# Attention spread between the tiles of a projection, q/k norm on token partitions, and a two-expert gather in an unrolled expert loop

## The chip, the cores and the metric

The kernel runs on one core of one Trainium2 chip. The metric is the device time of one execution in microseconds (us), as the median of several runs. The core's engines each follow their own instruction order and meet at semaphores: PE (TensorE, matrix multiplies into eight PSUM banks called `ps`), ACT (ScalarE), DVE (VectorE), POOL (GpSimd) and SP, which here only issues the loads of the weights.

## The reference, cut to what matters

The model has two layers over 256 latent tokens and 256 context tokens of width 1024, all in float32. The change lies in the second (odd) layer and in the expert stage behind it:

```python
p = modulate(x, norm1, sh1, sc1) @ w_in                 # q (8 heads), k, v (2 heads), short conv
q = axial_rope(rms_norm(q, q_norm), rows, cols)         # per head of 64 channels
k = axial_rope(rms_norm(k, k_norm), rows, cols)         # context keys: normed, not rotated
y_att = window_attention(q, k, v, kc, vc, sink)         # one softmax: window, context, sink
y_sc = gate_b * short_conv(gate_c * hx, conv_w)
x = x + g1 * (concat([y_att, y_sc]) @ w_out)
h = modulate(x, norm2, sh2, sc2)
top_val, top_idx = lax.top_k(h @ router_w + router_b, 2)
for e in range(8):
    out = out + combine[..., e:e+1] * swiglu(h, wg[e], wu[e], wd[e])   # hidden width 3584
x = x + g2 * out
```

## The kernel before

All weights stream from HBM in blocks of 128 x 2048 floats (1 MB), through a ring of six buffers `raw`, in one order that is fixed when the kernel is built (`_sequence`). SP issues a load as soon as the buffer six places earlier in that order is free (`load`, L465). A block of ordinary weights is split into two parts by ACT (`whi`, a rounded copy, L1049) and DVE (`wlo`, the rest, L1396), in a ring of three buffers, and the buffer in `raw` is free when DVE is done. Each product is then made of three matmuls (`three`, L509 to L511): high by high, high by low, low by high. Blocks of the adaptive norm's weights (`ada` in the first layer, `oda` in the second) aren't split: PE reads them from `raw` in `modulation` (L527), four matmuls a block, each into its own 32 output columns of the array, and their buffer is free when PE has read them.

In the odd layer, `oin` blocks hold the input projection: 18 column tiles of 128 channels. Tiles 0 and 1 are k and v, 2 to 5 are q, and from 6 on three kinds alternate: the gate (copied by ACT into `gcs`), hx (multiplied and convolved by DVE into `gcv`), and the second gate (multiplied by DVE into `ysc`). Tiles rotate through four PSUM banks. Between tiles 4 and 12 PE issues the q/k norm: a matmul of the squares with a block matrix that leaves the mean of each head on all of its channels (`qk_square`, L810), ACT takes the root over 128 x 512 values, DVE the reciprocal over as many (L1654) and the product (L1656), and a matmul rotates (`qk_rotate`, L818). Keys are laid into `kpad`, zero in the other head's 64 rows, values into `vpad`, zero in the other head's 64 columns.

Behind the last tile stands attention: `scores(g)` (L862) for four heads of one block of 128 queries, each 128 x 512; ACT and DVE scale and mask (`context_scores`, `maxima`), ACT takes exponentials, DVE normalizes (`probabilities`), PE transposes 128 x 128 pieces (L875), ACT copies them into `pt`, and PE multiplies by the values (L882). The eight last `oda` blocks (`modulation`) stand between the first scores and the transposes. Then come the output projection (`project_out`), the norm, the router, and the loop over experts.

In a round of that loop (`round_of`, 42 blocks) the 128 tokens of an expert are first picked out by a matmul with a one-hot matrix `hot` (`gather`, L936): 8 row tiles x 4 matmuls of 128 columns, written in two halves for the round that follows. The result is split into `ghi` and `glo`. Seven chunks of 512 channels go through gate and up (`chunk_in`, L968 to L970), a transpose and the down product (L998 to L1000), and in the round after, `scatter` (L944, L945) brings the result back to token order. The loop runs eight times on one body of code. A second loop, whose three rounds stand behind a condition, serves experts with more than 128 tokens.

Of the kernel before, what the change touches and what calls it, by code (L numbers as in the profile page):

```python
# [43 lines left out]
NTAB = NEXP + OVER + 1  # L44
# [96 lines left out]
def build(nc, a, out):  # L141
    ctx = ExitStack()
    with ctx:
# [81 lines left out]
        kpad = sb("kpad", [P, 2, T], where=odd)  # L225
        vpad = sb("vpad", [P, 4, 2, P], where=odd)
# [6 lines left out]
        sden = sb("sden", [P, 8], where=odd)  # L233
        mix = ExitStack()
        qraw = sb("qraw", [P, 3, T], where=mix)
        qsq = sb("qsq", [P, 3, T], where=mix)
        qn = sb("qn", [P, 3, T], where=mix)
        rr = sb("rr", [P, T], where=mix)
        ra = sb("ra", [P, L], where=mix)
        rb = sb("rb", [P, L], where=mix)  # L240
        vt = sb("vt", [P, T], where=mix)
        gcs = sb("gcs", [P, L], where=mix)
        gm = sb("gm", [P, L], where=mix)
        gcv = sb("gcv", [P, L], where=mix)
        rope = sb("rope", [P, 2, L], where=mix)
        rot = sb("rot", [P, P], where=mix)
        bd64 = sb("bd64", [P, P], where=mix)
        mix.close()
        sc = sb("sc", [P, 8, T], where=odd)
        pt = sb("pt", [P, 2, 4, P], where=odd)  # L250
# [32 lines left out]
        cw = sb("cw", [P, 2])  # L283
        hot = sb("hot", [P, 2, P], F32R)
        hott = sb("hott", [P, L], F32R)
        wslot = sb("wslot", [P, 1])
        ghi = sb("ghi", [P, KT, P], F32R)
        glo = sb("glo", [P, KT, P], F32R)
# [100 lines left out]
        q_root = sem("q_root")  # L389
        q_n = sem("q_n")  # L390
# [50 lines left out]
        block = ctx.enter_context(nc.Block())  # L441

# [54 lines left out]
        def _(pe):  # L497
# [231 lines left out]
            def four_tiles(blocks, order, widths, ready, done):  # L729
# [3 lines left out]
                for i, k in enumerate(order):  # L733
                    pe.wait_ge(ready[0], ready[1][i])
# [6 lines left out]
            def project_out(blocks, order, width, base, ready):  # L741
                four_tiles(blocks[0:2], order, 4 * (width,), (m_ready, ready), o_ps)
# [59 lines left out]
            def qk_square(y):  # L802
# [3 lines left out]
                if y == 1:  # L806
                    pe.wait_ge(v_done, 1)
                if y == 2:
                    pe.wait_ge(q_root, 1)
                mm(ps[4 + y % 2][:], bd64[:], qsq[:, y], start=True, stop=True).then_inc(q_ms, 1)  # L810

            def qk_rotate(y):
# [3 lines left out]
                if y == 2:  # L816
                    pe.wait_ge(q_done, 1)
                mm(ps[6 + y % 2][:], rot[:], qn[:, y], start=True, stop=True).then_inc(q_rot, 1)  # L818
# [9 lines left out]
            for n in range(4, 2 * OWIN):  # L828
# [3 lines left out]
                pe.wait_ge(*oin_free(n - 4))  # L832
                for k in range(KT):
                    m = three(ps[n % 4][:, 0:L], weights(("oin", j), k * 256 + q * P), hidden(k, L),
                              k == 0, k == KT - 1)
                m.then_inc(used if q else q_ps, 1)
                if n == 4:
                    qk_square(0)
                    transpose_v()
                if n == 6:  # L840
                    qk_rotate(0)
                    qk_square(1)
                if n == 8:
                    qk_square(2)
                if n == 9:
                    qk_rotate(1)
                if n == 11:
                    qk_rotate(2)


            pe.wait_ge(q_done, 3)
            pe.wait_ge(s_y, 4)
            def scores(g):

                for i in range(4):
                    head = HEADS[4 * (g % 2) + i]
                    if g:
                        pe.wait_ge(a_ctx, 4 * g + i - 3)
                        pe.wait_ge(a_loc, 4 * g + i - 3)
                    else:  # L860
                        pe.wait_ge(*oin_free(14 + (i + 2) % 4))
# [3 lines left out]
            def values(g):  # L865
                if g == 2:
                    pe.wait_ge(oa_read, 3)
                for i in range(5):
                    n, x = 4 * g + i, 4 * (g % 2) + i
                    if i < 4:  # L870
                        pe.wait_ge(a_p, n + 1)
                        if n >= 2:
                            pe.wait_ge(a_tc, n - 1)
                        for s in range(4):
                            m = nc.tensor.transpose(ps[4 + i % 2][:, s * P:(s + 1) * P],  # L875
# [1243 lines left out]
```

## Time and profile before

| | us |
|---|---|
| median of 3 runs (lowest to highest) | 1897.38 (1895.51 to 1898.24) |
| the profiled execution | 1895.53 |
| its span in the trace | 1893.7 |
| PE busy in the span | 1831.9 (97%) |
| DVE busy | 1335.9 (71%) |
| ACT busy | 998.5 (53%) |

The profile is one execution; its span begins with the first instruction and ends with the last. "Busy" is the time in which an instruction of the engine was under way. Matmuls overlap their neighbours, so how long one takes is read from the start of the next, not from its own duration. The granted clock (PEclk) is the mean share of 2.4 GHz that TensorE had in a stretch: 1.00 is 2.4 GHz and 0.50 is 1.2 GHz, its two levels.

### The profile page before, as it was taken

The page shows a single profiled execution, that of the slowest core. Times are in us where ns is not written, and L with a number is a line of the kernel's source. Part 1 is how long each engine was busy: PE and PEld are TensorE (multiplying, and loading weights), DVE is VectorE, ACT ScalarE, POOL GpSimd, SP SyncE. Part 2 cuts the span into 40 slices and gives each one's busy share as a digit, 9 for nine tenths or more (in the row PEclk, how much of TensorE's full clock was granted, in tenths as well). Part 3 has the DMA queues.
Part 4 walks back from the last instruction along what each step waited for, and adds up shares of the span by engine and source line. Part 5 has one row for each costly group of instructions (what it writes and reads, how often), then busy time and mean ns, then how long its engine had stood idle before and what let it go on. Part 6 is the DMA issues. An engine that isn't in the chain of part 4 may idle for free.

```text
span 1893.7 us, 23085 instructions
## 1 busy us (share of the span) xinstructions
PE 1831.9 (97%) x8862; PEld 1473.6 (78%) x8862; DVE 1335.9 (71%) x1271; ACT 998.5 (53%) x887; POOL 71.1 (4%) x67
## 2 busy tenths in 40 slices
PE   7999899999999999889999999999999999999997
PEld 3677787888888777587888888888888888888886
DVE  3553934545545568538888888888888888888887
ACT  3422323213122253526777777777777777777774
POOL 2100311000000020020000000000000000000000
PEclk9999999999999999988999999999999999999999
DMA  9454345323222364416999999998989999999894
GB/s 367 162 189 156 112 178 222 111 89 111 89 94 85 111 261 154 200 51 218 357 352 342 351 341 344 365 338 348 347 344 350 339 352 355 341 354 352 336 351 156
DMA packets 68566, 477.07 MB, mean 252 GB/s; under 512 B 7531, under 2 KB 9036, under 8 KB 11548
## 3 DMA queue, kind: packets, MB, share of 16 engines
q1 hardware_dynamic: 66176, 469.79, 66.4%
q0 software_dynamic: 1264, 4.20, 0.7%
q10 hardware_dynamic: 1068, 2.29, 0.4%
q8 instruction: 39, 0.64, 0.1%
q14 instruction: 19, 0.16, 0.0%
HBM read 475.20 MB, written 1.05 MB: 251 GB/s over the span
## 4 chain that ended last, share of the span: by engine, by line
PE 91%; DVE 4%; DMA 2%; ACT 1%; issue 1%; POOL 1%; SPq 0%; DVEq 0%; POOLq 0%; ACTq 0%
PE ps L968 11%; PE ps L970 11%; PE ps L969 11%; PE ps L509 10%; PE ps L511 10%; PE ps L510 10%; PE ps L998 6%; PE ps L1000 6%; PE ps L999 5%; PE ps L936 2%; PE ps L527 2%; PE ps L986 1%; DMA raw<-w_ada 1%; PE ps L882 1%; DVE wlo L1396 1%
## 5 line engine op out<-in xcount | busy, mean ns | idle before, releaser
L1396 DVE TENSOR_TENSOR wlo<-raw,whi 128x2048 fp32r<-128x2048 f32 x397 | 903.3, 2289 | 178.3 <-ACT whi L1049 177.8
L1049 ACT ACTIVATE whi<-raw 128x2048 fp32r<-128x2048 f32 x397 | 755.3, 1917 | 232.7 <-PE ps L970 99.1
L968 PE MATMUL ps<-whi,ghi 128*128 128x512 f32 x896 | 359.3, 401 | 1.6 <-DVE glo L1847 1.6
L970 PE MATMUL ps<-whi,glo 128*128 128x512 f32 x896 | 354.4, 396 | 0.0
L969 PE MATMUL ps<-wlo,ghi 128*128 128x512 f32 x896 | 354.0, 395 | 0.0
L509 PE MATMUL ps<-hhi,whi 128*128 128x512 f32 (+1 forms) x784 | 289.3, 369 | 3.3 <-DVE hlo L1473 3.3
L510 PE MATMUL ps<-hlo,whi 128*128 128x512 f32 (+1 forms) x784 | 285.6, 364 | 0.0
L511 PE MATMUL ps<-hhi,wlo 128*128 128x512 f32 (+1 forms) x784 | 285.4, 364 | 0.0
L970 PEld LDWEIGHTS ps<-whi,glo 128*128 128x128 f32 x896 | 169.2, 189 | 39.6
L968 PEld LDWEIGHTS ps<-whi,ghi 128*128 128x128 f32 x896 | 169.4, 189 | 38.0 <-issue 1.8
L969 PEld LDWEIGHTS ps<-wlo,ghi 128*128 128x128 f32 x896 | 169.5, 189 | 35.6
L998 PE MATMUL ps<-whi,athi 128*128 128x512 f32 x448 | 180.1, 402 | 0.0
L1000 PE MATMUL ps<-whi,atlo 128*128 128x512 f32 x448 | 176.9, 395 | 0.0
L999 PE MATMUL ps<-wlo,athi 128*128 128x512 f32 x448 | 176.7, 394 | 0.0
L509 PEld LDWEIGHTS ps<-hhi,whi 128*128 128x128 f32 x784 | 148.4, 189 | 36.1 <-issue 12.8
L510 PEld LDWEIGHTS ps<-hlo,whi 128*128 128x128 f32 x784 | 148.4, 189 | 23.9 <-issue 1.0
L511 PEld LDWEIGHTS ps<-hhi,wlo 128*128 128x128 f32 x784 | 148.3, 189 | 23.9
L1620 DVE SCALAR_TENSOR_TENSOR res<-ps,emod,res 128x256 f32<-128x256 f32 x176 | 77.1, 480 | 78.1 <-PE ps L511 78.1
L1049 ACT ACTIVATE ahi<-sil 128x512 fp32r<-128x512 f32 x22 | 13.5, 633 | 189.5 <-DVE sil L1629 189.5
L998 PEld LDWEIGHTS ps<-whi,athi 128*128 128x128 f32 x448 | 84.3, 188 | 27.0 <-issue 8.8
L1000 PEld LDWEIGHTS ps<-whi,atlo 128*128 128x128 f32 x448 | 84.4, 188 | 19.7
L999 PEld LDWEIGHTS ps<-wlo,athi 128*128 128x128 f32 x448 | 84.5, 189 | 17.3
(279 smaller groups left out, 1727.1 us busy)
## 6 DMA issues: line engine op xcount, KB each, us to landing
raw<-w_moe SPq DMA_DIRECT2D x337, 1024.0 KB, 6.9
raw<-w_ffn SPq DMA_DIRECT2D x33, 1024.0 KB, 5.0
raw<-w_ada SPq DMA_DIRECT2D x24, 1024.0 KB, 6.8
raw<-w_oda SPq DMA_DIRECT2D x24, 1024.0 KB, 5.1
raw<-w_in SPq DMA_DIRECT2D x10, 1024.0 KB, 7.1
raw<-w_oin SPq DMA_DIRECT2D x9, 1024.0 KB, 6.7
raw<-w_out SPq DMA_DIRECT2D x4, 1024.0 KB, 4.9
raw<-w_oout SPq DMA_DIRECT2D x4, 1024.0 KB, 4.9
```

The lines of the kernel that those rows point to most:

```text
L509: mm(dst, w[0], x[0], start=start, stop=False)
L510: mm(dst, w[0], x[1], start=False, stop=False)
L511: return mm(dst, w[1], x[0], start=False, stop=stop)
L968: mm(ps[bank][:], ghi[:, k], w[0], start=(k == 0), stop=False)
L969: mm(ps[bank][:], ghi[:, k], w[1], start=False, stop=False)
L970: m = mm(ps[bank][:], glo[:, k], w[0], start=False, stop=(k == KT - 1))
L998: mm(ps[4 + n][:], athi[:, f], w[0], start=(c == 0 and f == 0), stop=False)
L999: mm(ps[4 + n][:], athi[:, f], w[1], start=False, stop=False)
L1000: m = mm(ps[4 + n][:], atlo[:, f], w[0], start=False, stop=(c == NCH - 1 and f == 3))
L1049: return nc.scalar.activation(dst, src, ACT.Copy, scale=scale)
L1396: vv.tensor_tensor(wlo[:, at % SPLIT], raw[:, slot], whi[:, at % SPLIT].bitcast(F32), ALU.subtract).then_inc(raw_free[slot], 1)
L1620: m = vv.scalar_tensor_tensor(out=res[:, d, at], in0=ps[4 + d % 3][:, at], scalar=emod[:, 40 + d, h:h + 1], in1=res[:, d, at], op0=ALU.mul ...
```

## The change

The projection's tiles from 4 on rotate through three banks (0, 1, 7), and attention's steps are issued between them, in banks 2 to 6. The keys lie in `kt` with both heads stacked, and a score multiplies 64 rows of the array by a 64-row slice of it; the values' matmuls give 64 output columns each, two heads at once. The eight `oda` blocks are read behind tile 17, and half of the output projection is issued before the second half of attention. The norm's means are taken per token (two columns for each of four token tiles), so root and reciprocal run over 128 x 8 values, and a matmul against the identity spreads them to channels (`qk_wide`). The gather works for a pair of experts, 256 columns at a time, into `hhi` and `hlo`, and each round issues half of a pair's gather. The loop runs twice over four rounds written out, and the three overflow rounds are written out as well.

```diff
-    seq += [("oin", b) for b in range(2, OWIN)] + [("oout", b) for b in range(3)]
-    seq += [("oda", i) for i in range(2 * UNIT, 3 * UNIT)] + [("oout", 3)]
+    seq += [("oin", b) for b in range(2, OWIN)]
+    for b in range(2):
+        seq += [("oda", 2 * UNIT + 2 * b), ("oda", 2 * UNIT + 2 * b + 1), ("oout", b)]
+    seq += [("oout", 2)] + [("oda", i) for i in range(2 * UNIT + 4, 3 * UNIT)] + [("oout", 3)]
...
-                mm(ps[4 + y % 2][:], bd64[:], qsq[:, y], start=True, stop=True).then_inc(q_ms, 1)
+                for j in range(4):
+                    m = mm(ps[4][:, 2 * j:2 * j + 2], qsq[:, y, j * P:(j + 1) * P], heads, start=True, stop=True)
+                m.then_inc(q_ms, 1)
+            def qk_wide(y):
+                pe.wait_ge(q_inv, y + 1)
...
+                for j in range(4):
+                    for g in range(2):
+                        m = mm(ps[5][64 * g:64 * g + 64, j * P:(j + 1) * P],
+                               qinv[:, y, 2 * j + g:2 * j + g + 1].to_broadcast([P, 64]), ident[:],
+                               start=True, stop=True, tile_position=(0, 64 * g))
+                m.then_inc(q_wide, 1)
...
-                    mm(ps[i][:], qt[:, head % 4, g // 2 * P:(g // 2 + 1) * P], kpad[:, head // 4, :],
-                       start=True, stop=True).then_inc(a_s, 1)
+                    if x >= 2:
+                        pe.wait_ge(a_loc, x - 1)
+                    rows_of = slice(64 * (head // 4), 64 * (head // 4) + 64)
+                    mm(ps[2 + i % 2][:], qt[rows_of, head % 4, g // 2 * P:(g // 2 + 1) * P], kt[rows_of, :],
+                       start=True, stop=True, tile_position=(64 * (head // 4), 0)).then_inc(a_s, 1)
...
+            def weigh_pair(p):
+                pe.wait_ge(a_tc, 2 * p + 2)
...
+                for s in range(4):
+                    for g in range(2):
+                        m = mm(ps[6][64 * g:64 * g + 64, (p % 4) * P:(p % 4 + 1) * P],
+                               vk[:, s, 64 * g:64 * g + 64], pt[:, (2 * p + g) % 4, s, :],
+                               start=(s == 0), stop=(s == 3), tile_position=(0, 64 * g))
+                m.then_inc(a_o, 1)
...
+            project_in(9)
+            qk_rotate(2)
+            scores(0, 0)
+            project_in(10)
+            scores(0, 1)
...
+            project_in(17)
+            pe.wait_ge(s_gc, 4)
+            fillers(0, UNIT)
+            pe.wait_ge(a_loc, 16)
...
+            four_tiles(out_blocks[0:2], out_order, 4 * (L,), (m_ready, out_ready), o_ps, first)
+            turn_pair(4)
+            to_columns(5, 7, 0)
...
-            def gather(h, made, bank=7):
+            def gather(n, pair, made, bank=7):
                 pe.wait_ge(hot_made, made)
-                for kk in range(4):
-                    k = 4 * h + kk
+                for kk in range(2):
+                    k = 2 * n + kk
                     for i in range(4):
                         src = hklo if i % 2 else hkhi
-                        m = mm(ps[bank][:, kk * P:(kk + 1) * P], src[:, i // 2, k * P:(k + 1) * P], hot[:, i // 2],
-                               start=(i == 0), stop=(i == 3))
+                        m = mm(ps[bank][:, kk * 2 * P:(kk + 1) * 2 * P], src[:, i // 2, k * P:(k + 1) * P],
+                               hot[:, pair % 2, i // 2], start=(i == 0), stop=(i == 3))
...
-                    if c == NCH - 1:
-                        spare(5)
-                        gather(0, r + 2)
+                    if c >= 5:
+                        spare(c)
+                        gather(2 * (s % 2) + c - 5, s // 2 + 1, r + 4)
...
-                spare(6)
-                gather(1, r + 2)
...
-            with pe.Fori(0, NEXP) as r:
-                round_of(r)
+            with pe.Fori(0, NEXP // TURNS) as q:
+                for s in range(TURNS):
+                    round_of(q * TURNS + s, s)
             crowded = pe.value_load(infoi[0:1, 0:1], min_val=0, max_val=OVER)
-            with pe.Fori(NEXP, NEXP + OVER) as r:
-                with pe.If(r < crowded + NEXP):
-                    round_of(r)
+            for i in range(OVER):
+                with pe.If(crowded > i):
+                    round_of(NEXP + i, i)
...
-                own.step(vv.reciprocal(rr[:], rr[:]))
+                vv.reciprocal(qinv[:, y], qroot[:, y]).then_inc(q_inv, 1)
```

Where the moved steps now stand is seen from the order of the instructions. On PE, before, behind the last tile of the projection: L862 is a score, L527 a modulation (four matmuls, of which the first waits for its load); the names in brackets are the semaphores waited for.

```order
L862 MATMUL ps<-kpad,qt 128x512 [waits s_hx]
L862 MATMUL ps<-kpad,qt 128x512 [waits s_y] x2
L862 MATMUL ps<-kpad,qt 128x512 [waits s_gc]
L527 MATMUL ps<-raw,scond 32x512 [waits raw_loaded5]
L527 MATMUL ps<-raw,scond 32x512 x3
L862 MATMUL ps<-kpad,qt 128x512 [waits a_loc,a_ctx] x4
```

In the changed kernel, on PE behind tile 15: L894 are transposes, L885 scores, L904 the products with the values, L529 to L531 the projection's matmuls of tile 16.

```order
L894 MATMUL ps<-ident,sc 128x128 [waits a_tc,a_p]
L894 MATMUL ps<-ident,sc 128x128 x3
L885 MATMUL ps<-kt,qt 128x512 [waits a_loc] x2
L904 MATMUL ps<-pt,vk 64x128 [waits a_tc]
L904 MATMUL ps<-pt,vk 64x128 x7
```

The scores have moved from behind the projection to between its tiles, in pairs, each of which waits for the masks of the pair before; no modulation stands among them any more.

On SP, the loads from the last input block on, before (`raw_free` is the ring's buffer that a load waits for):

```order
L465 DMA raw<-w_oin 128x2048 [waits raw_free5]
L465 DMA raw<-w_oout 128x2048 [waits raw_free0]
L465 DMA raw<-w_oout 128x2048 [waits raw_free1]
L465 DMA raw<-w_oout 128x2048 [waits raw_free2]
L465 DMA raw<-w_oda 128x2048 [waits raw_free3]
L465 DMA raw<-w_oda 128x2048 [waits raw_free4]
```

And in the changed kernel:

```order
L485 DMA raw<-w_oin 128x2048 [waits raw_free5]
L485 DMA raw<-w_oda 128x2048 [waits raw_free0]
L485 DMA raw<-w_oda 128x2048 [waits raw_free1]
L485 DMA raw<-w_oout 128x2048 [waits raw_free2]
L485 DMA raw<-w_oda 128x2048 [waits raw_free3]
L485 DMA raw<-w_oda 128x2048 [waits raw_free4]
L485 DMA raw<-w_oout 128x2048 [waits raw_free5]
L485 DMA raw<-w_oout 128x2048 [waits raw_free0]
```

Before, the three output blocks took buffers 0 to 2 ahead of all `oda` blocks. Now the first four `oda` blocks hold buffers 0, 1, 3 and 4, and the third output block and the four `oda` blocks behind it wait for buffers 0 to 4 in turn, that is, for the first modulations among others.

## Rows read from the trace of the kernel before

**Rows 1.** Stages by window: busy time of each engine, granted clock, DMA share, GB/s.

```profile
core 0: us, PE busy (x) PEld busy (x) DVE busy (x) ACT busy (x) POOL busy (x), PEclk, DMA share, GB/s
702.00:752.80 50.80, 46.79 (x354) 43.23 (x355) 45.17 (x49) 20.18 (x24) 0.00 (x0) 1.00 0.44 150
752.80:809.00 56.20, 48.55 (x296) 32.99 (x297) 28.89 (x61) 31.89 (x73) 0.00 (x0) 0.94 0.45 184
855.10:863.80 8.70, 7.11 (x33) 6.92 (x33) 6.10 (x32) 2.15 (x3) 0.00 (x0) 0.50 0.00 0
992.80:1119.60 126.80, 126.80 (x588) 103.47 (x587) 108.48 (x68) 90.68 (x64) 0.00 (x0) 1.00 0.94 346
```

**Rows 2.** Waits of PE, 702 to 809 us: total, times, longest.

```profile
PE ps L527 <- DMA raw<-w_oda: 3.6, 2, 3.0
PE ps L818 <- DVE qn L1656: 2.8, 2, 1.6
```

**Rows 3.** DVE by time: start, duration, line, operation, what ended the idle time.

```profile
722.28 3.35 DVE L1654 RECIPROCAL rr<-rr 128x512 f32<-128x512 f32 x1
852.17 0.48 DVE L1810 TENSOR_SCALAR hot<-iota,ptab 128x128 fp32r<-128x128 f32 x2
```

**Rows 4.** Loop rounds on PE: the same step in first and last round.

```profile
947.92 0.27 PE L1025 MATMUL ps<-ident,hot 128*128 128x128 f32 x1
...
1835.60 0.27 PE L1025 MATMUL ps<-ident,hot 128*128 128x128 f32 x1
```

**Rows 5.** Chain that ended last, gathers: initial one, then two of a round.

```profile
855.10 7.11 PE ps L936 x32
...
1231.20 1.73 PE ps L936 x16
...
1239.00 1.74 PE ps L936 x16
```

**Rows 6.** PE by time, two matmuls of 256 columns in `scatter`.

```profile
1148.45 0.28 PE L944 MATMUL ps<-hott,yhi 128*128 128x256 f32 x1
1148.57 0.28 PE L945 MATMUL ps<-hott,ylo 128*128 128x256 f32 x1
```

**Rows 7.** Chain that ended last, attention: values, transposes, columns of the norm's parameters.

```profile
775.86 0.89 PE ps L882 x8
776.76 0.44 PE ps L875 x4
...
779.04 0.79 PE ps L539 x8
```

**Rows 8.** PE by time, modulations and scores behind the projection (x16: two modulations).

```profile
752.81 1.92 PE L527 MATMUL ps<-raw,scond 128*32 128x512 f32 x16 [1.23 <-issue]
754.66 3.70 PE L862 MATMUL ps<-kpad,qt 128*128 128x512 f32 x8
758.29 1.07 PE L527 MATMUL ps<-raw,scond 128*32 128x512 f32 x8
```

**Rows 9.** SP's issue of a load, DMA rate, last modulation, start of output projection.

```profile
759.20 0.33 SPq L465 DMA_DIRECT2D raw<-w_oda  x1
...
764.00:766.00 2.00, 2.00 (x20) 0.39 (x12) 1.97 (x3) 1.99 (x5) 0.00 (x0) 1.00 1.01 426
...
770.69 1.06 PE L527 MATMUL ps<-raw,scond 128*32 128x512 f32 x8 [2.96 <-DMA raw<-w_oda]
...
809.02 0.36 PE L509 MATMUL ps<-hhi,whi 128*128 128x256 f32 x1
```

**Rows 10.** DMA queues of 860 to 1000 us, then of 1000 to 1800 us.

```profile
q8 instruction: 4, 0.07, 0.2%
...
q1 hardware_dynamic: 38211, 278.29, 92.9%
```

**Rows 11.** Loads, median us to landing; PE's wait ahead of the last scatter.

```profile
raw<-w_moe SPq DMA_DIRECT2D x337, 1024.0 KB, 6.9
...
1883.42 0.38 PE L944 MATMUL ps<-hott,yhi 128*128 128x256 f32 x1 [2.81 <-DVE ylo L1857]
```

More of the change, by code:

```diff
@@ L43 @@
 OVER = 3
-NTAB = NEXP + OVER + 1
+NTAB = NEXP + OVER + 3
+TURNS = 4
 RAW = 6
@@ L441, in build, with oin_tile, gathered, piece @@
         block = ctx.enter_context(nc.Block())
+        heads = bd64[:].rearrange("p (g c) -> p g c", g=2)[:, :, 0:1]
+        def oin_tile(n):
+            return ps[n] if n < 4 else ps[(0, 1, 7)[(n - 4) % 3]][:, 0:L]
+        def gathered(tile, k, turn):
+            at = turn // 2 % 2 * 2 * P + turn % 2 * P
+            return tile[:, k, at:at + P]
+        def piece(tile, n, pair):
+            return tile[:, 2 * n:2 * n + 2, pair % 2 * 2 * P:pair % 2 * 2 * P + 2 * P]
+        def one_hots(t, turn):
+            return hot[:, turn // 2 % 2, t, turn % 2 * P:turn % 2 * P + P]
         def oin_free(n):
@@ L727, in _, with four_tiles @@
             even_columns(2)
-            def four_tiles(blocks, order, widths, ready, done):
+            def four_tiles(blocks, order, widths, ready, done, part=range(KT)):
                 for name in blocks:
@@ new lines, in fillers @@
+            def fillers(n, m):
+                for i in range(n, m):
+                    modulation("oda", 2 * UNIT + i, 7)
+            first, last = range(KT // 2), range(KT // 2, KT)
+            project_in(4)
+            qk_square(0)
+            transpose_v()
+            project_in(5)
+            qk_square(1)
+            project_in(6)
+            qk_wide(0)
+            qk_square(2)
+            project_in(7)
+            qk_rotate(0)
+            qk_wide(1)
+            project_in(8)
@@ L949, in _, with round_of @@
             pe.wait_ge(t_lo, 4)
-            gather(0, 1)
-            gather(1, 1, bank=0)
-            def round_of(r):
+            for n in range(4):
+                gather(n, 0, 2, bank=(7, 0, 1, 2)[n])
+            def round_of(r, s):
                 def block_wait(i):
@@ new lines, in _ @@
+            dve.wait_ge(c_mask, 16)
+            for n in range(10):
+                through(*SPLIT_BLOCKS[ORDER["oin", n // 2] + 2])
+                gated(n)
+                if n == 4:
+                    pad_v()
+                    qk_inverse(0)
+                if n == 5:
+                    qk_inverse(1)
+                if n == 6:
+                    qk_norm(0)
+                    qk_inverse(2)
+                if n == 7:
+                    qk_turn(0)
+                    qk_norm(1)
+                if n == 8:
+                    qk_turn(1)
+                    qk_norm(2)
@@ L1750, in _ @@
+            through("oout", 0)
+            local_scores(3, 0)
+            gated(16)
+            local_scores(3, 1)
+            maxima(2)
+            gated(17)
+            through("oout", 1)
+            dve.wait_ge(m_hi, 9)
+            vv.tensor_tensor(hlo[:, 4:8, 0:L], ysc[:], hhi[:, 4:8, 0:L].bitcast(F32), ALU.subtract).then_inc(m_ready, 1)
+            maxima(3)
+            probabilities(2)
+            through("oout", 2)
+            attended_lo(0)
+            probabilities(3)
             odd_mod(2, 7)
```

478 lines of the change are left out of this document (233 added, 245 removed).

## The prediction, made before the changed kernel had run

> **What bounds the kernel now.** I read the stages by window first, since the shares of the whole span mix stages with different limits. In a steady round of the expert loop PE is busy for 126.80 of 126.80 us, ACT and DVE for 91 to 108, and the DMA moves 346 GB/s [rows 1], where it reached 426 elsewhere [rows 9]. PE's order of work is the bound there, and the first and last of eight rounds are the same step 887.68 us = 7 x 126.81 apart [rows 4], so the loop's end costs nothing between them. What leaves PE's list in a round comes off the time eight times.
>
> The second layer's attention is different: from the fourth projection tile to the start of the output projection (702.0 to 809.0 us, which I call stretch A, 107.0 us) PE is busy for 46.79 + 48.55 = 95.3 us and idle for 11.7 [rows 1]. The list of PE's waits names 3.6 us of it behind loads of `oda`, 2.8 behind the normalized q/k [rows 2]; the last 5.3 are short waits in the softmax and the norm. Ahead of the loop the chain runs through one gather of 7.11 us with PE at half clock [rows 5, 1], which the first expert waits for.
>
> The pieces of A, each from one row: 14 projection tiles x 24 matmuls x 0.12 us = 40.3 (0.12 is the step between two matmuls of 256 columns [rows 6]); 16 scores at 0.91 (four in 758.29 - 754.66 = 3.63 us [rows 8]; a float32 matmul shows as two records) = 14.5; eight modulations at 0.93 (two in 1.85 [rows 8]) = 7.4; 16 heads x 0.89 values and 0.44 transposes [rows 7] = 14.2 and 7.0; columns 0.8 [rows 7]; norm 6 x 512 columns, priced like a score at 0.86 to 0.91, so 5.2, and 0.4 for transposes of v. That is 89.8. Busy time is 5.5 more; a granted clock of 0.94 over 56.2 us is some 6.7 us at half speed, so 3.4 of it, and 2 us stay unexplained.
>
> **The change part by part.**
>
> *Stretch A, work.* Projection, squares, rotations, transposes, columns and modulations keep their price: 40.3 + 2.6 + 2.6 + 0.4 + 7.0 + 0.8 + 7.4 = 61.1. (A square is now four matmuls of two columns; the squares stream as the weights, so I leave the price.) A pair of scores works on two halves of the array's rows. If both run together a pair costs 0.91, if one after the other 1.82. Column tiles are shown to run together: a modulation's four matmuls of 512 columns cost 0.93, hardly more than one score [rows 8]. Halves by rows are not shown. I am near the lower end, at 1.05: 8.4 for eight pairs. A pair of value products: 0.89 to 1.78; I take 1.1, since eight short matmuls each bring their own weights: 8.8. `qk_wide` is the same shape, three times 1.1 = 3.3. The work is 81.6.
>
> *Stretch A, waits.* The load order decides this. Ring places 0 to 5 hold `oda` 16, 17, `oout` 0, `oda` 18, 19, `oout` 1. So the third output block waits for modulation 16, and `oda` 20, 22, 23 for 17, 18, 19, none of which are read before tile 17 is done. Then five loads are due at once (third output block, `oda` 20 to 23): 5 x 1.049 MB at 426 GB/s = 12.3 us. The same stall exists in small today: `oda` loads are still being issued at 759.20, behind the first modulations, and a later modulation waits 2.96 us [rows 9]. From the first modulation the last block lands after some 1 + 12.3 + 2 (a load alone is slower to land than its transfer; in the rounds it takes 6.9 [rows 11]), and with the last modulation this is 16 to 18 us for 7.4 of work: 10 us idle, against 3.6 now. The 2.8 at the rotations go, as three reciprocals of 3.35 [rows 3] become ones of 8 columns. The other 5.3 I keep, although most of the softmax now stands beside tiles: masks and maxima share DVE with the splits of weights. DVE (busy for 45.17 of 50.80 us in the tile stretch, to which most of its 28.89 us of the attention stretch is now added [rows 1], less 10 for the reciprocals) is close to full, and this is the cover that could fail; one such wait cost at most 1.6 so far [rows 2], so 0 to 5 more. The 3.4 of half clock I keep too: the idle 10 us come in one piece.
>
> After: 81.6 + 10 + 5.3 + 3.4 = 100.3, a gain of **6.7** (bounds: 15.4 with no idle but the loads', pairs fully overlapped and no half clock; -7 with pairs one after the other). The output projection costs the same wherever it stands.
>
> *Tiling.* Column tiles and full matmuls follow each other without a visible gap now: the modulation at 758.29 starts where the scores' 3.70 us (from 754.66) end [rows 8], so I charge nothing for a change of tile form. The Trainium skill, TensorEngine Tiling (Array Packing), Key Properties, says that changing the tiling mode drains TensorE; by the row the sum stays as it is, and what the rule would make of it is the second rival.
>
> *First gather.* Two one-hot matrices instead of one: +0.48 for a further DVE operation [rows 3]. The matmuls double in columns, not in number: 32 now took 7.11, or 0.22 each at half clock; 32 of 256 columns at twice 0.12 are 7.7. Loss **1.1** (0 to 7.1, if columns set the price).
>
> *Rounds.* A round issues 2 x 16 gather matmuls of 128 columns, 1.73 + 1.74 = 3.47 us [rows 5], 0.108 each; a matmul of 256 columns costs 0.12 [rows 6], hardly more. So in pairs a round has 16 x 0.12 = 1.92, and gains 1.55; eight rounds **12.4** (0, if columns set the price; 13.9 at 0.108). ACT and DVE split the same elements, DMA would move 42 blocks in 125.25 us, 352 GB/s, under the 426 seen.
>
> *Loop.* One jump back instead of seven, and three rounds written out that are skipped one by one. PE's code is now some four times as long as a body that was fetched once: the DMA queue of instructions moved 4 packets between 860 and 1000 us and none later [rows 10]. A round with those packets in it was no longer than one without (126.81 on average over all seven [rows 4]), so code that is read on in order costs nothing. A jump is not that: I bound it by nothing (the loop now jumps for nothing) and by four jumps x 6.9 us, a landing among the loads of weights [rows 11]. At the end PE waits 2.81 us for DVE's `ylo` [rows 11], which covers a part. I take **1** us, near the lower bound, as the skips lie where PE waits anyhow.
>
> Sum: 6.7 - 1.1 + 12.4 - 1 = 17.0; 1895.53 - 17.0 = 1878.5. The profiled execution was 1.85 us under the median of the runs (1897.38), so the median is predicted at **1880.4**.
>
> **Rivals.**
> - *Pairs do not overlap.* The array's halves, by rows or by columns, could take turns: then 16 x 0.91 + 8 x 1.78 + 3 x 1.78 = 34.1 instead of 20.5, +13.6: 1894. For: no row shows halves by rows. Against: the modulations' four in 0.93.
> - *A drain at every change of tile form.* About 40 changes (into and out of eight score pairs, eight value pairs, three spreads, the modulations); at one short float32 matmul each, 0.22 [rows 7], this is +8.8: 1889. Against: no gap at 758.29.
> - *The waits vanish.* The short waits (5.3) go because the tiles cover them, and the pairs are at their lower bounds (-3.4): 1872. For: the softmax has several tiles' time. Against: DVE is near full there.
> - *The gather costs by column* and so doesn't do what it is made for: rounds as before, first gather +6.6 more: 1880.4 + 12.4 + 6.6 = 1899. Against: 0.12 for 256 columns [rows 6], at full clock.
> - *Slower: instruction fetch.* The loop's jump back and three skips over a written-out round each find PE without code, and wait for it behind weights in flight: 4 x 6.9 = 27.6, instead of 1: 1907. It decides from 18 us in all, 4.5 a jump. For: the body no longer stays where the first rounds left it [rows 10]. Against: at the end the ring of weights is empty, so a fetch meets no traffic, and the 2.81 us there hide some. The Trainium skill, Runtime: NRT & Kernel Launch, Instruction fetch mechanics, says that a taken branch to a target outside the fetched window has to be fetched before the engine goes on; no run so far shows such a jump on PE.
>
> **How the numbers follow.** Forecast 0.52 (1875 to 1886); waits vanish 0.12; drains 0.10; pairs take turns 0.12; gather by column 0.05; fetch 0.05; other things 0.04. The range 1868 to 1895 leaves out the two last rivals, a part of the turn-taking and a rest, some 0.17. A measurement of this kernel tells 0.2% (3.8 us) from no change: faster ends at 1893.6, which halves the case of turn-taking. Faster 0.52 + 0.12 + 0.10 + 0.06 + 0.02 = 0.82, same 0.06 + 0.05 + 0.01 = 0.12, slower 0.05 + 0.01 = 0.06.
>
> **What the profile after should show.** A round of 125.2 us instead of 126.8, PE still without idle, gather matmuls 0.12 us apart; a pair of scores in about 1.05 us, eight value matmuls in 1.1; no reciprocal of 128 x 512; some 10 us of PE's waits on loads of `oda` behind tile 17; packets of the instruction queue in every round, and PE idle of under 2 us at the jump back in the middle of the loop. The prediction is wrong if PE stands still for several us at that jump or behind the last round, if scores come 0.9 apart, or if attention's waits on DVE between tiles add up to more than the 5.3 kept.

## The result, and the profile of the changed kernel

The changed kernel takes 1890.18 us (median of 8 runs, 1889.02 to 1892.14), the kernel before 1896.64 (8 runs): a ratio of 0.9967, 95% interval 0.9959 to 0.9976. It is faster, by 6.5 us. Forecast were 1880.4 and a range of 1868 to 1895: the time lies in the range, the gain is well under half of the 17 us that the sum gave. The profiled execution took 1890.24 us, its span is 1888.4; against 1895.53 and 1893.7 before.

The stages by window, in the columns of [rows 1]: tiles 15 to 17 with attention between them, the eight modulations, and a steady stretch of the loop.

```profile
752.00:776.50 24.50, 23.82 (x205) 19.07 (x206) 17.44 (x37) 14.59 (x32) 0.00 (x0) 1.00 0.10 41
776.50:793.80 17.30, 10.85 (x66) 1.71 (x65) 13.18 (x21) 9.39 (x21) 0.00 (x0) 0.70 0.89 361
...
992.80:1119.60 126.80, 125.05 (x578) 102.53 (x577) 109.72 (x68) 90.45 (x64) 0.00 (x0) 1.00 0.96 352
```

In the loop PE was busy without a gap before [rows 1]; now 1.75 us of 126.8 are idle. What PE waits for, in the whole span (us in total, times, longest; "issue" is idle time in which no semaphore explains the wait):

```profile
PE ps L1064 <- DVE atlo L1962: 14.0, 8, 1.8
PE ps L1010 <- issue: 10.8, 1, 10.8
...
PE ps L547 <- DMA raw<-w_oda: 6.4, 4, 4.8
```

The first two are new. L1064 is the first matmul of a down product, `atlo` the low parts of the activations; it stands idle once in each of eight rounds. L1010 is the first matmul of the last scatter, and its 10.8 us lie at the end of the kernel, where 2.81 us of wait for `ylo` stood before [rows 11].

The same step in the first and the last round, on PE by time, which answers to [rows 4]:

```profile
941.71 0.38 PE L1091 MATMUL ps<-ident,hot 128*128 128x128 f32 x2
...
1822.25 0.38 PE L1091 MATMUL ps<-ident,hot 128*128 128x128 f32 x2
```

The gathers on the chain that ended last (start, us, step), which answer to [rows 5], and the idle at the loop's jump:

```profile
850.76 5.85 PE ps L1002 x32
...
953.93 0.96 PE ps L1002 x8
971.80 0.96 PE ps L1002 x8
...
1362.79 1.64 issue
```

Seven rounds take 880.54 us instead of 887.68. The row at 1362.79 is the loop's one jump back: that round took 127.44 us, each of the six others 125.5. Where the 5.3 us of the two spans came from, with the rows of before:

| stretch | before | after | won |
|---|---|---|---|
| start to first gather | 855.10 | 850.76 | 4.3 |
| to the first expert's first matmul | 8.7 | 8.5 | 0.2 |
| to the one-hot step of round 1 | 84.1 | 82.4 | 1.7 |
| seven rounds | 887.7 | 880.5 | 7.1 |
| to the last down product's end | 45.0 | 44.5 | 0.5 |
| to the end of the span | 13.1 | 21.6 | -8.5 |

(The last down product ends where the last scatter's wait begins: 1883.42 - 2.81 before, 1877.62 - 10.83 now.) The end gives back nearly all that the rounds gain (1.7 + 7.1 + 0.5 = 9.3). The first row is less sure than the others: with the second layer as before, the first gather starts at 855.1 to 858.6 us in four profiles, and with the changed one at 849.5 to 855.1 in nine (that with the load order put back left out), on average 4.9 earlier.

In the second layer the chain that ended last shows the new steps at their prices: L842 spreads the inverse roots, L885 is a pair of scores (x4: a score shows as two records), L904 a pair of value products, L547 modulations.

```profile
713.48 1.02 PE ps L842 x16
...
749.79 1.06 PE ps L885 x4
...
760.20 1.02 PE ps L904 x16
761.22 1.35 PE ps L885 x4
...
776.53 3.61 PE ps L547 x32
780.16 12.14 DMA raw<-w_oda
792.35 1.51 PE ps L547 x8
```

A pair of scores takes 1.06 us where a single one took 0.91 [rows 8]: halves of the array by rows do work at once. A pair of value products takes 1.02 instead of two times 0.89 [rows 7]. Two of the eight pairs of scores, right behind value products, take 1.35. What happens in the first of them is seen record by record, with the pair ahead of it, and DVE's masks (L1756) between the two:

```profile
759.07 0.70 PE L885 MATMUL ps<-kt,qt 64*128 64x512 f32 x2
...
760.64 0.76 DVE L1756 SCALAR_TENSOR_TENSOR sc<-ps,mask 128x256 f32<-128x256 f32 x2 [2.62 <-ACT sc L1114]
761.15 0.69 PE L885 MATMUL ps<-kt,qt 64*128 64x512 f32 x1
761.45 0.82 PE L885 MATMUL ps<-kt,qt 64*128 64x512 f32 x2
```

In the pair at 759.07 both scores start at once: two records end after 0.70 us, as one does at 761.15. In the pair at 761.15 the second score starts only at 761.45, 0.05 us behind the second mask (760.64 + 0.76 = 761.40), for which the program makes it wait. The other slow pair starts its second score at 771.32, and that mask ends at 771.27. So the 0.3 us are a wait for DVE, which PE's list doesn't count, as PE is busy with the first score. One more pair, at 735.44, took 2.40 us; PE had waited 2.1 us for masks, and the granted clock was 0.52 from 735 to 742.

### The profile page after: what moved, and what is told of

It is laid out like the page before. It is cut to its first block, busy times and chain, and to the rows that moved or that the text cites. A ratio compares the mean times of both kernels' runs of the same rounds, so it can differ in the third digit from the quotient of the medians.

```text
span 1888.4 us, 22885 instructions
## 1 busy us (share of the span) xinstructions
PE 1801.0 (95%) x8800; PEld 1449.2 (77%) x8800; DVE 1327.6 (70%) x1276; ACT 988.1 (52%) x883; POOL 69.4 (4%) x65
## 3 DMA queue, kind: packets, MB, share of 16 engines
HBM read 475.20 MB, written 1.05 MB: 252 GB/s over the span
## 4 chain that ended last, share of the span: by engine, by line
PE 90%; DVE 4%; ACT 2%; issue 2%; DMA 1%; POOL 1%; ACTq 0%; DVEq 0%; POOLq 0%
PE ps L1034 11%; PE ps L529 11%; PE ps L1036 11%; PE ps L1035 11%; PE ps L531 10%; PE ps L530 10%; PE ps L1064 5%; PE ps L1066 5%; PE ps L1065 5%; PE ps L547 2%; DVE wlo L1466 1%; PE ps L1002 1%; PE ps L1052 1%; ACT whi L1114 1%; POOL ssum L2016 1%
## 5 line engine op out<-in xcount | busy, mean ns | idle before, releaser
L1034 PE MATMUL ps<-whi,hhi 128*128 128x512 f32 x896 | 355.7, 397 | 5.0 <-DVE hlo L1938 2.7
L1036 PE MATMUL ps<-whi,hlo 128*128 128x512 f32 x896 | 350.7, 391 | 0.0
L1035 PE MATMUL ps<-wlo,hhi 128*128 128x512 f32 x896 | 349.2, 390 | 0.0
L529 PE MATMUL ps<-hhi,whi 128*128 128x512 f32 (+1 forms) x784 | 290.0, 370 | 4.9 <-DVE hlo L1543 3.3
L531 PE MATMUL ps<-hhi,wlo 128*128 128x512 f32 (+1 forms) x784 | 286.6, 365 | 0.0
L1034 PEld LDWEIGHTS ps<-whi,hhi 128*128 128x128 f32 x896 | 168.3, 188 | 39.1 <-issue 4.9
L1036 PEld LDWEIGHTS ps<-whi,hlo 128*128 128x128 f32 x896 | 168.1, 188 | 36.9
L1035 PEld LDWEIGHTS ps<-wlo,hhi 128*128 128x128 f32 x896 | 168.6, 188 | 32.8
L1064 PE MATMUL ps<-whi,athi 128*128 128x512 f32 x448 | 179.1, 400 | 14.0 <-DVE atlo L1962 14.0
L529 PEld LDWEIGHTS ps<-hhi,whi 128*128 128x128 f32 x784 | 149.4, 191 | 42.3 <-issue 19.3
L531 PEld LDWEIGHTS ps<-hhi,wlo 128*128 128x128 f32 x784 | 149.3, 190 | 23.9
L1064 PEld LDWEIGHTS ps<-whi,athi 128*128 128x128 f32 x448 | 84.1, 188 | 41.4 <-DVE atlo L1962 15.9
L1066 PEld LDWEIGHTS ps<-whi,atlo 128*128 128x128 f32 x448 | 84.1, 188 | 18.9
```

The source lines that it names most:

```text
L529: mm(dst, w[0], x[0], start=start, stop=False)
L531: return mm(dst, w[1], x[0], start=False, stop=stop)
L1034: mm(ps[bank][:], gathered(hhi, k, s), w[0], start=(k == 0), stop=False)
L1035: mm(ps[bank][:], gathered(hhi, k, s), w[1], start=False, stop=False)
L1036: m = mm(ps[bank][:], gathered(hlo, k, s), w[0], start=False, stop=(k == KT - 1))
L1064: mm(ps[4 + n][:], athi[:, f], w[0], start=(c == 0 and f == 0), stop=False)
```

## The experiments

Each is timed against the kernel before on its own chip; the changed kernel's 0.9967 is the mark beside which the ratios stand.

**The end: three skips, or something else there.** The theory: PE has to wait for code behind each overflow round that it skips.

```diff
-            for i in range(OVER):
-                with pe.If(crowded > i):
-                    round_of(NEXP + i, i)
+            def overflow(i):
+                with pe.If(crowded > i):
+                    round_of(NEXP + i, i)
+                    if i + 1 < OVER:
+                        overflow(i + 1)
+            overflow(0)
```

> The changed kernel, but on PE the three written-out overflow rounds stand inside one another's condition, so that one skip passes all three. Theory (each skip of a written-out round makes PE wait for code, about 3.6 us, and three of them are the 10.8 us of idle behind the last down product): the idle falls to 2.2 to 4 us (the low parts of the last result are there 2.2 us after that product), the time by about 7 us, to 13.5 us below the kernel before. Rival (one long wait whatever is skipped, for a register's value or for the target of the last jump): the idle stays at 10 to 11 us and the time 6.5 us below the kernel before.

And without the overflow rounds on PE at all:

```diff
-            for i in range(OVER):
-                with pe.If(crowded > i):
-                    round_of(NEXP + i, i)
```

> The changed kernel without the three overflow rounds on PE (none is run with these inputs); the register with the number of crowded experts is still read there. Theory (waits for code behind skips): the idle ahead of the last scatter falls from 10.8 to 2.2 us, which is the wait for the low parts, and the time by 8.6 us. Rival (the read of the register, or anything else at the loop's end): idle of 8 to 11 us stays, time unchanged.

Measured: 1883.53 with nested conditions and 1882.77 without the rounds, against 1897.76 before (ratios 0.9926, 0.9909 to 0.9943, and 0.9926, 0.991 to 0.9943). The last scatter with one skip:

```profile
1871.54 0.39 PE L1010 MATMUL ps<-hott,yhi 128*128 128x256 f32 x1 [2.22 <-DVE ylo L1952]
```

and with none:

```profile
1867.48 0.39 PE L1010 MATMUL ps<-hott,yhi 128*128 128x256 f32 x1 [2.22 <-DVE ylo L1946]
```

Both wait 2.22 us, for `ylo`. So 8.6 of the 10.8 us come of the second and third skip, and a single skip ends within the wait that is there anyway. The register is read in all three kernels and is not the cause. The skips themselves are in the traces, as branches of PE's sequencer (count, shortest, median and longest in ns, first and last start), first in the changed kernel, then with nested conditions:

```profile
L1104 PEldq COMPARE_BRANCH  x3: 3986/4684/5042, 1863.6 to 1872.4; - x3
...
L1104 PEldq COMPARE_BRANCH  x1: 3733/3733/3733, 1866.2 to 1866.2; - x1
```

The three take 4.0, 4.7 and 5.0 us, one behind the other; the first runs while PE still works off matmuls that were issued ahead of it. The loop's branches in the changed kernel (L1099) and those at the overflow rounds of the kernel before (L1039) read:

```profile
L1099 PEldq COMPARE_BRANCH  x2: 83/2764/5446, 1358.6 to 1862.6; - x2
...
L1039 PEldq COMPARE_BRANCH  x3: 221/227/3852, 1877.6 to 1882.8; - x3
```

The jump back takes 5.4 us, of which 1.64 show as idle, and the loop's end 0.08. The kernel before had its three skips in a loop over one body: one took 3.85 us, hidden behind the last matmuls and the wait for `ylo`, the two others 0.22. The changed kernel's DMA queue of instructions agrees: it moves packets while PE stands still (1866 to 1878 us, packets, MB, share), where nothing else is to be loaded.

```profile
q8 instruction: 4, 0.07, 3.3%
```

The Trainium skill, Runtime: NRT & Kernel Launch, Instruction fetch mechanics, says that a branch taken to code outside the fetched window has to wait for it; these runs agree, at 4.0 to 5.4 us for each such branch of the changed kernel.

**The wait in each round.** In the kernel before, the second gather of a round stood between the last transposes and the last down product (1.74 us, the second of the gathers in [rows 5] is such a one), just while ACT and DVE make `athi` and `atlo`. The change issues both gathers earlier, and the place is empty. First one of them is put back, then both:

```diff
-                    if c >= 5:
-                        spare(c)
-                        gather(2 * (s % 2) + c - 5, s // 2 + 1, r + 4)
+                    if c == NCH - 1:
+                        spare(5)
+                        gather(2 * (s % 2), s // 2 + 1, r + 4)
...
                 turn(NCH - 1)
+                spare(6)
+                gather(2 * (s % 2) + 1, s // 2 + 1, r + 4)
                 down(NCH - 1)
```

> The changed kernel with the second gather of a round put back between the last transposes and the last down product, where it stood before the change. Theory (the 1.75 us of wait for the low parts of the last activations in each round was covered there by a gather of 1.74 us, and lost its cover): the wait falls to about 0.8 us, since a gather now takes 0.96; 8 x 0.96 = 7.7 us less, about 14 us below the kernel before. Rival (the wait is the work of ACT and DVE, which come late whatever PE does): wait and time unchanged.

```diff
-                    if c >= 5:
-                        spare(c)
-                        gather(2 * (s % 2) + c - 5, s // 2 + 1, r + 4)
...
                 turn(NCH - 1)
+                for n in range(2):
+                    spare(5)
+                    gather(2 * (s % 2) + n, s // 2 + 1, r + 4, bank=(7, 3)[n])
                 down(NCH - 1)
```

> The changed kernel with both gathers of a round between the last transposes and the last down product, the second one in another bank. Theory: 1.92 us of gathers cover the whole 1.75 us of wait: 14 us less, about 20 us below the kernel before, with at most 1 us of wait given back where the next pair's splits come late at the start of every second round. Rival: as in the run with one gather; or the two splits push the block splits of ACT and DVE back and the wait moves to the next round's first blocks, 1 to 2 us a round, so that nothing is won over one late gather.

(ACT and DVE split the gathered halves in the same places.) With one late: 1885.41 against 1897.76, ratio 0.9933 (0.9915 to 0.9951), and PE's list of waits still has

```profile
PE ps L1064 <- DVE atlo L1964: 6.3, 8, 0.8
```

With both: 1880.05, ratio 0.9917 (0.9898 to 0.9937); a round takes 123.85 us, and the wait is no longer in the list. On the chain the gathers stand where the idle was:

```profile
976.53 0.44 PE ps L1052 x4
976.97 1.92 PE ps L1002 x16
978.89 0.32 PE ps L1064
```

The wait fell from 1.75 by 0.96 and then to nothing, as the theory has it. The rival, by which ACT and DVE would be late whatever PE does, falls. One part of the expectation didn't come: by the ratios the times fell by some 6 and 10 us instead of 7.7 and 14. Some of it went at the jump back (those rounds were 4.3 and 3.2 us longer than the others in these two profiles, 1.9 in the changed kernel's).

**The load order.**

```diff
+    seq += [("oin", b) for b in range(2, OWIN)] + [("oout", b) for b in range(3)]
+    seq += [("oda", i) for i in range(2 * UNIT, 3 * UNIT)] + [("oout", 3)]
```

(in place of the changed order)

> The changed kernel with the loads in the order of before: three output blocks ahead of the eight modulation blocks. Theory (the stall behind tile 17 comes from the five loads that wait for the first modulations): only two or three loads are then late, the modulations take 10 to 13 us instead of 17.3, and the time falls by 4 to 6 us, to about 11.5 us below the kernel before. Rival (the split buffers hold the output blocks back, so that as many loads are late; or the first half of the output projection waits instead): within 1 us of the changed kernel.

Measured: 1897.5 against 1896.87, ratio 1.0001 (0.9992 to 1.0011), some 7 us slower than the changed kernel. The modulations wait longer, not shorter:

```profile
PE ps L545 <- DMA raw<-w_oda: 12.9, 4, 7.4
```

My theory was wrong here and the rival right in its mechanism, though it put the time within 1 us of the changed kernel's: a load behind an output block waits until that block has been split, ACT and DVE are in the softmax by then, and in this trace the `oda` loads behind the output blocks are issued from 780.5 to 791 us, where the changed kernel issues all four within 2 us of 778.4.

**All rounds written out, and the kernel before with four rounds written out** (each on PE, ACT and DVE; PE's lines are shown).

```diff
-            with pe.Fori(0, NEXP // TURNS) as q:
+            for q in range(NEXP // TURNS):
```

> The changed kernel with all eight rounds written out on PE, ACT and DVE, so that no loop jumps back there. Theory (the 1.64 us of idle at the jump is the wait for code, and code read in order is free): 1.6 us less, hardly outside the spread, and no idle between the fourth and fifth round. Rival (twice the code is not free): any idle that the profile puts down to issue inside a round.

```diff
-            with pe.Fori(0, NEXP) as r:
-                round_of(r)
+            with pe.Fori(0, NEXP // 4) as q:
+                for s in range(4):
+                    round_of(q * 4 + s)
```

> The kernel before, with its loop of eight rounds as a loop of two turns over four rounds written out, on PE, ACT and DVE; nothing else changed, the overflow loop included. It asks why matmuls of the rounds are 0.227 to 0.229 us apart in the changed kernel, and 0.232 in the kernel before. Theory (it comes with the code that is written out): they are 0.228 here too, 504 x 0.0035 = 1.8 us a round, some 12 us less in all, 1.6 given back at the jump. Rival (it comes with the other layout of the gathered tokens or with the other attention): 0.232 stays, and the time is that of the kernel before within 2 us.

Neither came out as expected. With eight rounds written out: 1895.77 against 1896.87, ratio 0.9995 (0.9986 to 1.0005). The idle at the jump is gone, but four of seven rounds take 127.2 us, the others 125.6. In a long one, right behind the wait for `atlo` (columns as in [rows 1]):

```profile
981.60:986.00 4.40, 4.37 (x13) 3.42 (x14) 2.29 (x1) 0.74 (x2) 0.00 (x0) 0.63 0.99 372
```

The granted clock was 0.63 there, that is half speed for most of it, after PE had stood still for 1.81 us. In the changed kernel's profile the wait, 1.75 us there, is not followed by it.

The kernel before with four rounds written out: 1900.52 against 1896.87, ratio 1.0016 (1.0006 to 1.0025), slower; its rounds take 126.9 us, as before, 131.2 the one with the jump. So writing rounds out doesn't make matmuls follow each other faster, and costs the jump.

**Why matmuls of the rounds stand closer in the changed kernel.** The gather gained 3.47 - 1.92 = 1.55 us a round and the new wait took 1.75, yet a round is 1.3 us shorter. Two rows of gate and up and two of the down product of the kernel before, PE by time, each with 16 steps from the one to the other (0.2325 us each):

```profile
1004.38 0.39 PE L968 MATMUL ps<-whi,ghi 128*128 128x512 f32 x1
...
1008.10 0.39 PE L969 MATMUL ps<-wlo,ghi 128*128 128x512 f32 x1
...
1016.26 0.39 PE L999 MATMUL ps<-wlo,athi 128*128 128x512 f32 x1
...
1019.98 0.40 PE L1000 MATMUL ps<-whi,atlo 128*128 128x512 f32 x1
```

And two of the changed kernel's down product, also 16 apart (0.2288 each):

```profile
1010.18 0.39 PE L1066 MATMUL ps<-whi,atlo 128*128 128x512 f32 x1
...
1013.84 0.39 PE L1064 MATMUL ps<-whi,athi 128*128 128x512 f32 x1
```

Three kernels move tiles that are read as weights, and nothing else. The kernel before with the gathered tokens in `hhi` and `hlo`:

```diff
-        ghi = sb("ghi", [P, KT, P], F32R)
-        glo = sb("glo", [P, KT, P], F32R)
+        ghi = hhi[:, :, 0:P]
+        glo = hlo[:, :, 0:P]
```

> The kernel before, with the gathered tokens written into the first 128 columns of hhi and hlo (free by then) instead of tiles of their own, and nothing else changed; the tiles behind them, the activations athi and atlo among them, move down by 8 KB. In the rounds of the changed kernel matmuls follow each other after 0.2287 us, before after 0.2325, and writing rounds out did not bring it. Theory (the place from which the weights of a matmul are read sets it): gate and up go to 0.229 here, 336 x 0.0038 = 1.3 us a round or 10 us in all; down follows or not by its own tiles. Rival (it comes with the gather by pairs or another part of the change): 0.2325 stays, time that of the kernel before.

The changed kernel with `athi` and `atlo` where they lay before:

```diff
+        pad = sb("pad", [P, 1264])
         sg = sb("sg", [P, CHUNK])
```

> The changed kernel with an empty tile of 5056 bytes ahead of sg, so that sg, am, athi and atlo lie at the addresses that they had before. Theory (place): down, which reads athi and atlo as weights, goes back to 0.2325, 168 x 0.0038 = 0.6 us a round or 5 us in all, gate and up stay at 0.2287. Rival (place is without effect): both stay, time that of the changed kernel, 6.5 us below the kernel before.

And the kernel before with everything from `ghi` on 128 bytes higher:

```diff
+        pad = sb("pad", [P, 32])
         ghi = sb("ghi", [P, KT, P], F32R)
```

> The kernel before, with an empty tile of 128 bytes ahead of ghi, which moves ghi, glo, sg, am, athi and atlo up by 128 bytes and changes nothing else. So far the tiles read as weights at 0.2325 us began at multiples of 256 bytes (210176, 214272, 222464, 224512), those read at 0.227 to 0.2295 did not (114816, 131200, 217408, 219456). Theory (how a tile lies against 256 bytes sets it): gate, up and down all go to 0.2287, 504 x 0.0038 = 1.9 us a round, 15 us in all, about 1881. Rival (the region of the memory, upper against lower, or distance to another tile, sets it): 0.2325 stays and the time is that of the kernel before.

Measured: tokens in `hhi`, 1890.73 against 1896.73, ratio 0.9967 (0.9954 to 0.9979), a round 125.87 instead of 126.81; 6 us in all, where 10 were expected. Sixteen steps of gate and up take 3.63 us (0.227), of down 3.71 (0.232):

```profile
1010.00 0.39 PE L969 MATMUL ps<-wlo,hhi 128*128 128x512 f32 x1
...
1013.63 0.39 PE L970 MATMUL ps<-whi,hlo 128*128 128x512 f32 x1
...
1015.63 0.39 PE L999 MATMUL ps<-wlo,athi 128*128 128x512 f32 x1
...
1019.34 0.39 PE L1000 MATMUL ps<-whi,atlo 128*128 128x512 f32 x1
```

The shifted changed kernel: 1894.73, ratio 0.9994 (0.9985 to 1.0004), slower than the changed kernel by 4 to 5 us; gate and up keep 0.228, down is back at 0.2325:

```profile
1014.82 0.39 PE L1066 MATMUL ps<-wlo,athi 128*128 128x512 f32 x1
...
1018.54 0.39 PE L1067 MATMUL ps<-whi,atlo 128*128 128x512 f32 x1
```

And 128 empty bytes in the kernel before: 1883.25 against 1897.66, ratio 0.9927 (0.9911 to 0.9944), 14 us faster by that alone; a round is 125.11 us, the steps are 0.2275 in gate and up and 0.229 in down:

```profile
1010.41 0.39 PE L970 MATMUL ps<-wlo,ghi 128*128 128x512 f32 x1
...
1014.05 0.39 PE L971 MATMUL ps<-whi,glo 128*128 128x512 f32 x1
...
1016.04 0.40 PE L1000 MATMUL ps<-wlo,athi 128*128 128x512 f32 x1
...
1019.71 0.39 PE L1001 MATMUL ps<-whi,atlo 128*128 128x512 f32 x1
```

Each time the step follows the tile that is read as weights, and the tile's start (listed in the expectation of the run with 128 bytes) against 256 bytes: slow at multiples of it, fast at 64 and 128 beyond. Upper or lower memory is no explanation, since 128 bytes suffice. The tiles that these matmuls stream, `whi` and `wlo`, stayed in place throughout, so it is not shown whether the start itself counts or how it lies to them.

**Both repairs together**, with the loop of two turns (conditions nested on PE, ACT and DVE) and with eight rounds written out:

> The changed kernel with both gathers of a round between the last transposes and the last down product, and the overflow rounds inside one another's condition on PE, ACT and DVE. If the two costs are separate, as the theories have it, they add up: 10 + 8 to 8.6 us under the changed kernel, 24 to 26 below the kernel before; about 1872. If the skip's wait and the round's wait were one thing (code that arrives late in both), the sum is less, 20 below.

> As the run with late gathers and nested conditions, and all eight rounds written out on PE, ACT and DVE. In the changed kernel writing out eight rounds cost some 5 us, and its profile shows half clock behind the wait for the activations in four of seven rounds, 1.55 us each. If the half clock comes of that wait, it is gone here, with the wait, and the jump's 2 to 3 us are won: 2 to 3 us under the run with the loop. If code written out at length costs time by itself, this run is slower than that one.

Measured against 1896.73: 1870.1 with the loop, ratio 0.986 (0.9843 to 0.9876), and 1868.78 written out, ratio 0.9859 (0.9842 to 0.9875). The two costs add up as expected, and both versions beat both kernels. Written out, every round takes 123.95 us and none shows the half clock, now that the wait ahead of it is gone; but the 2 to 3 us at the jump can't be told apart from the spread of these runs.

## Why the prediction missed, step by step

- **Stretch A** (gain of 6.7 forecast): some 5. The first gather starts 4.3 us earlier although a second pair of one-hots, 0.5 us, now stands ahead of it. The 6.7 held 2 us too many: the 107.0 before contain "2 us" that "stay unexplained", and the sum for after leaves them out without a reason. Like against like, 89.8 + 11.7 + 3.4 = 104.9 against 100.3, the gain is 4.6. Prices were near: value pairs and spreads 1.02 for 1.1, reciprocals gone from the path, five pairs of scores 1.06 to 1.11 for 1.05, two 1.35, one 2.40 at half clock. The rival by which pairs take turns is refuted. The stall of the modulations came as worked out from the ring: 17.3 us from the first to behind the last (forecast 16 to 18) against 7.4 at full clock; PE was idle for 6.4 us of them, and the granted clock was 0.70. That the change puts the loads in another order is not to blame for it; the order of before is some 7 us worse. PE's waits for ACT and DVE were 2.8 us between the tiles and 1.6 ahead of the rest of the output projection, near the 5.3 kept, so the rival by which they vanish didn't come either.
- **Tiling.** The two pairs of 1.35 us are a wait for masks, as shown above. The Trainium skill, TensorEngine Tiling (Array Packing), Key Properties, has a drain at each change of mode; a pair of scores at full clock, with its changes into and out of the form, takes 0.15 to 0.2 us more than one full score where no mask is late, and a drain there costs no more than that. The rival of drains, +8.8 us, didn't happen.
- **First gather** (loss of 1.1): PE's clock rose within it (granted 0.68 on average from 850.7 to 857.0 us), it took 5.85 us instead of 7.7, and nothing was lost. That the clock rose was luck; but "twice 0.12" was too dear as well, since in the part at half clock 256 columns follow each other after 0.214 us, as 128 did before.
- **Rounds** (gain of 12.4). The gather itself was priced right to the hundredth: 1.92 us, so the rival of a price by column falls. The step failed in its first sentence, "What leaves PE's list in a round comes off the time eight times": the second gather wasn't only work, it covered the making of `athi` and `atlo`. Moving it away opened 1.75 us, 14.0 in eight rounds, more than the 12.4 gained. I counted how many instructions a gather has and not what stood behind it on PE. What the rounds still won, 1.3 us each, came of where tiles lie, which I had not thought of: 128 bytes alone gave the kernel before 1.7 us a round. That 1.3 is near the forecast 1.55 is luck.
- **Loop** (loss of 1). This is the other step that failed, and in number the larger: "I take 1 us, near the lower bound, as the skips lie where PE waits anyhow". The wait for `ylo` covers one skip. The second and third add 8.6 us, and the jump back 1.9: 10.5 us. The rival "instruction fetch" named the mechanism and the place, and asked 27.6 for four jumps; the four branches take 4.0, 4.7, 5.0 and 5.4, and what PE had been given ahead and the wait for `ylo` hide a part. The sentence "no run so far shows such a jump on PE" was not so: the branch of 3.85 us (L1039) stood in the trace of the kernel before, at the end where the ring of weights is empty, and could have priced the skips.

The time lies in the range all the same, but the prediction's own sign of being wrong came: PE stands still for 10.8 us behind the last round. With the two failed steps mended, the kernel takes 1870, 10 us under the forecast. By an estimate from the steps (504 x 0.0035 us in each of eight rounds, 14 us) the place of the tiles, which the sum did not have, gives about that.

Open: why half clock follows the wait of 1.81 us in four rounds of the version with eight written out, and the waits of 1.70 to 1.75 us in no other profile; and why the jump back cost between 1.0 and 6.7 us in the profiles of the versions with a loop. Where it cost 4.3 us or more, in three of them, the granted clock was 0.50 to 0.60 in 3 us read behind it; in the others it stayed at 1.00.

## What to carry to other kernels

Before moving work on the engine that is the bound, look at what stands behind it: a short step between a producer and its consumer may be the cover of a latency, and then its move costs more than its shrinking gains. Conditions over long written-out code that is seldom run belong inside one another, so that the usual case takes one jump; the price of a jump can stand in the trace already, among the sequencer's branches, where other work hides it. And when a loop's matmuls are slower by a few nanoseconds than the same shape elsewhere in the trace, try where their weights lie.

## What the runs showed of the hardware

- A tile read as weights by 128 x 512 float32r matmuls at a start that is a multiple of 256 bytes gave a step of 0.2325 us, at 64 or 128 bytes beyond 0.227 to 0.229; 128 bytes took 1.7 us off a round of 126.8. Only these starts were tried, and only in the rounds, with loads, ACT and DVE at work beside.
- A skip over a written-out round (over 1100 instructions on PE) took 4.0 to 5.0 us in PE's sequencer with the DMA queues empty of loads, a jump back over four such rounds 5.4 among loads; PE's time shows only what outlasts the matmuls issued ahead. Code read in order cost nothing that the profile shows, even when all eight rounds were written out.
- Two float32 scores on the halves of the array by rows start at once and took 1.06 us together, one alone 0.91.
- At half clock, matmuls of the gather with 128 and with 256 columns both followed each other after 0.214 us; at full clock those of 256 after 0.12.
